# Value rows gathered by token and summed by four 32-column matmuls side by side, in place of slot by slot through diagonals

### What is the reference?

```python
def peer(x, w_q, sub_keys, u_tab, v_tab):
    ...
    q = (xt @ w_q).reshape(T, PEER_HEADS, 2, PEER_QDIM // 2)
    s = jnp.einsum('thpd,pnd->thpn', q, sub_keys, preferred_element_type=jnp.float32)
    sc, idx = lax.top_k(s, PEER_TOPK)
    cand = (sc[:, :, 0, :, None] + sc[:, :, 1, None, :]).reshape(T, PEER_HEADS, -1)
    cand_idx = (idx[:, :, 0, :, None] * N_KEYS + idx[:, :, 1, None, :]).reshape(T, PEER_HEADS, -1)
    top_sc, top_pos = lax.top_k(cand, PEER_TOPK)
    experts = jnp.take_along_axis(cand_idx, top_pos, axis=-1)
    gates = jax.nn.softmax(top_sc, axis=-1)
    ...
    def block(args):
        xb, eb, gb = args
        act = jax.nn.gelu(jnp.einsum('ted,td->te', u_tab[eb], xb), approximate=False)
        return jnp.einsum('te,ted->td', gb * act, v_tab[eb])
```

### What was edited?

The v rows of a token are gathered together: one gather takes the 128 experts of one token, one slot on each partition. For that the experts and the weights of a tile are transposed once all 8 of its heads are weighed, and the weights are laid out in `spread`, zero but for one column of each 32x32 block row. Four tokens, one in each quarter of the tile, are summed by four matmuls with 32 stationary columns, each of which writes its own 32 partitions of the output bank. The v gathers of the first tile are issued in steps 8 to 15 and those of the second tile behind the last step. A step finds two other heads in place of three, and the 16 heads left over (`late`) come behind the loop. The ring of u buffers shrinks from 10 to 6; that of v stays at 8, and is handed back in fours. ScalarE makes no diagonals. The declarations of three semaphores are left out of the diff below.

```diff
@@ -71,7 +71,9 @@
 
 
 
-    U_RING, V_RING, DIAG_RING, SCORE_RING, GATES = 10, 8, 4, 4, 4
+    U_RING, V_RING, SCORE_RING, GATES = 6, 8, 4, 4
+    QUADS = 4
+    PER_QUAD = P // QUADS
     ident, iota = consts["ident"], consts["iota"]
     w_q = st.sb("w_q", [P, KT, 2 * PEER_HEADS * P])
     keys_t = st.sb("keys_t", [P, 2, N_KEYS])
@@ -98,14 +100,17 @@
     gate_r = st.sb("gate_r", [P, GATES])
     dots = st.sb("dots", [P, GATES, TOPK])
     gelu = st.sb("gelu", [P, GATES, TOPK])
-    weight = st.sb("weight", [P, GATES, TOPK])
-    diag = st.sb("diag", [P, DIAG_RING, P])
+    expert_f = st.sb("expert_f", [P, FIRST_TILES, SLOTS])
+    weight = st.sb("weight", [P, FIRST_TILES, SLOTS])
+    expert_t = st.sb("expert_t", [P, FIRST_TILES, P], U32)
+    spread = st.sb("spread", [P, QUADS, PER_QUAD, PER_QUAD])
     norm = LayerNormBuffers(st)
     sum_all = st.sb("sum_all", [P, TILES, PEER_HEADS])
 
     q_ps = st.ps("q_ps", [P, 2, P])
     score_ps = [st.ps(f"score_ps{r}", [P, 2, N_KEYS]) for r in range(SCORE_RING)]
     y_ps = [st.ps(f"y_ps{r}", [P, HALF]) for r in range(2)]
+    turn_ps = st.ps("turn_ps", [P, 2, P])
 
     keys_in, ln_in = st.sem("keys_in"), st.sem("ln_in")
     w_q_in = [st.sem(f"w_q_in{h}") for h in range(PEER_HEADS)]
...
@@ -130,14 +137,20 @@
 
 
 
+    on_diagonals = spread[:, :, :, :].rearrange("p j c m -> p j (c m)")[:, :, ::PER_QUAD + 1]
+
     own = [(t, h) for t in range(FIRST_TILES) for h in range(PEER_HEADS)]
     dense = range(TILES - DENSE_TILES, TILES)
     others = [(t, h) for t in (*dense, *range(FIRST_TILES, TILES - DENSE_TILES)) for h in range(PEER_HEADS)]
-    each = len(others) // len(own)
-    assert each * len(own) == len(others)
+    each = 2
     batches = [own[:1]] + [own[n + 1:n + 2] + others[each * n:each * (n + 1)] for n in range(len(own))]
-    order = [head for batch in batches for head in batch]
+    late = others[each * len(own):]
+    order = [head for batch in batches for head in batch] + late
     place = {head: r for r, head in enumerate(order)}
+
+    def token_of(i):
+
+        return (i % QUADS) * PER_QUAD + i // QUADS
 
     with nc.Block() as block:
         @block.sync
@@ -158,26 +171,34 @@
 
         @block.gpsimd
         def _(pool):
-            def gather(n, s, rows, landed, table):
-                t, h = own[n]
-                at = h * TOPK + s
+            def gather(index, rows, landed, table):
                 nc.gpsimd.indirect_dma_start(
-                    rows[:, :], None, table,
-                    bass.IndirectOffsetOnAxis(ap=routes["expert"][:, t, at:at + 1], axis=0)).then_inc(landed, 16)
+                    rows[:, :], None, table, bass.IndirectOffsetOnAxis(ap=index, axis=0)).then_inc(landed, 16)
 
             def gather_u(n):
                 pool.wait_ge(routed, place[own[n]] + 1)
                 for s in range(TOPK):
                     at_least(pool, u_read, n * TOPK + s - U_RING + 1)
-                    gather(n, s, u_rows[(n * TOPK + s) % U_RING], u_in[(n * TOPK + s) % U_RING], dram["u"])
-
-            gather_u(0)
+                    at = own[n][1] * TOPK + s
+                    gather(routes["expert"][:, own[n][0], at:at + 1], u_rows[(n * TOPK + s) % U_RING],
+                           u_in[(n * TOPK + s) % U_RING], dram["u"])
+
+            def gather_v(t, i):
+
+                token = token_of(i)
+                at_least(pool, v_summed, (t * P + i) // QUADS - V_RING // QUADS + 1)
+                gather(expert_t[:, t, token:token + 1], v_rows[(t * P + i) % V_RING], v_in[(t * P + i) % V_RING], dram["v"])
+
             for n in range(len(own)):
-                if n + 1 < len(own):
-                    gather_u(n + 1)
-                for s in range(TOPK):
-                    at_least(pool, v_summed, n * TOPK + s - V_RING + 1)
-                    gather(n, s, v_rows[(n * TOPK + s) % V_RING], v_in[(n * TOPK + s) % V_RING], dram["v"])
+                gather_u(n)
+                if n >= PEER_HEADS:
+                    if n == PEER_HEADS:
+                        pool.wait_ge(experts_turned, 1)
+                    for i in range(TOPK):
+                        gather_v(0, (n - PEER_HEADS) * TOPK + i)
+            pool.wait_ge(experts_turned, 2)
+            for i in range(P):
+                gather_v(1, i)
 
         @block.tensor
         def _(pe):
@@ -198,27 +219,52 @@
                                             start=True, stop=True)
                 last.then_inc(scored, 1)
 
+            def turn_slots(t):
+
+                pe.wait_ge(weighed, (t + 1) * PEER_HEADS)
+                at_least(pe, weights_spread, t)
+                nc.tensor.transpose(turn_ps[:, 0, :], expert_f[:, t, :], ident[:, :])
+                nc.tensor.transpose(turn_ps[:, 1, :], weight[:, t, :], ident[:, :]).then_inc(slots_turned, 1)
+
+            def sum_v(t, g):
+
+                for i in range(g * QUADS, (g + 1) * QUADS):
+                    n = t * P + i
+                    pe.wait_ge(v_in[n % V_RING], n // V_RING * 16 + 16)
+                if g == 0:
+                    pe.wait_ge(weights_spread, t + 1)
+                    at_least(pe, y_read, t)
+                for c in range(2):
+                    for i in range(g * QUADS, (g + 1) * QUADS):
+                        j = i % QUADS
+                        last = nc.tensor.matmul(y_ps[c][j * PER_QUAD:(j + 1) * PER_QUAD, :], spread[:, j, g, :],
+                                                v_rows[(t * P + i) % V_RING][:, c * HALF:(c + 1) * HALF],
+                                                start=(g == 0), stop=(g == PER_QUAD - 1))
+                last.then_inc(v_summed, 1)
+
             pe.wait_ge(keys_in, 16)
             score(own[0])
             for head in batches[1]:
                 score(head)
             for n in range(len(own)):
+                if n == PEER_HEADS:
+                    turn_slots(0)
                 following = batches[n + 2] if n + 2 < len(batches) else []
-                for head in following[:2]:
+                for i, head in enumerate(following):
                     score(head)
-                if n % PEER_HEADS == 0:
-                    at_least(pe, y_read, n // PEER_HEADS)
-                for s in range(TOPK):
-                    pe.wait_ge(diag_done, n * TOPK + s + 1)
-                    pe.wait_ge(v_in[(n * TOPK + s) % V_RING], (n * TOPK + s) // V_RING * 16 + 16)
-                    for c in range(2):
-                        last = nc.tensor.matmul(y_ps[c][:, :], diag[:, s % DIAG_RING, :],
-                                                v_rows[(n * TOPK + s) % V_RING][:, c * HALF:(c + 1) * HALF],
-                                                start=(n % PEER_HEADS == 0 and s == 0),
-                                                stop=(n % PEER_HEADS == PEER_HEADS - 1 and s == TOPK - 1))
-                    last.then_inc(v_summed, 1)
-                    if s in (3, 7) and len(following) > 2 + s // 4:
-                        score(following[2 + s // 4])
+                    if n >= PEER_HEADS and i < 2:
+                        sum_v(0, (n - PEER_HEADS) * 4 + 2 * i)
+                        sum_v(0, (n - PEER_HEADS) * 4 + 2 * i + 1)
+                if n >= PEER_HEADS and len(following) < 2:
+                    for i in range(2 * len(following), 4):
+                        sum_v(0, (n - PEER_HEADS) * 4 + i)
+            for i, head in enumerate(late[:4]):
+                score(head)
+            turn_slots(1)
+            for g in range(PER_QUAD):
+                sum_v(1, g)
+                if g % 2 == 1 and 4 + g // 2 < len(late):
+                    score(late[4 + g // 2])
 
         @block.scalar
         def _(act):
@@ -247,17 +293,14 @@
                 nc.scalar.activation(gelu[:, g, :], dots[:, g, :], ACT.Gelu).then_inc(gelu_done, 1)
                 if n + 1 < len(own):
                     exponentials(n + 1)
-                if n == PEER_HEADS + 2:
-                    norm.root(nc, act, 0)
                 for head in following[:2]:
                     copy_queries(head)
-                act.wait_ge(weighed, n + 1)
-                for s in range(TOPK):
-                    at_least(act, v_summed, n * TOPK + s - DIAG_RING + 1)
-                    nc.scalar.activation(diag[:, s % DIAG_RING, :], ident[:, :], ACT.Copy,
-                                         scale=weight[:, g, s:s + 1]).then_inc(diag_done, 1)
-                    if s in (7, 11) and len(following) > 2 + (s - 4) // 4:
-                        copy_queries(following[2 + (s - 4) // 4])
+                for head in following[2:]:
+                    copy_queries(head)
+            for i, head in enumerate(late):
+                copy_queries(head)
+                if i == 5:
+                    norm.root(nc, act, 0)
             act.wait_ge(lessened, 1)
             nc.scalar.activation(routes["top"][:, FIRST_TILES:TILES, :], routes["top"][:, FIRST_TILES:TILES, :],
                                  ACT.Exp).then_inc(all_exp, 1)
```

(44 more changed lines are left out.)

### What did one profiled run look like?

One profiled execution on the slowest core, in us unless ns is written; L12 is line 12 of the kernel. 1 busy time (PEld: TensorE's weight loads), 2 busy tenths in 40 slices (PEclk: granted clock), 3 DMA queues, 4 the chain that ended last, 5 costly groups with the idle time before them and its releaser, 6 DMA issues. The chain is left out here.

```text
span 3933.6 us, 37657 instructions
## 1 busy us (share of the span) xinstructions
PE 3462.4 (88%) x12149; PEld 2028.4 (52%) x12149; DVE 2522.1 (64%) x5273; ACT 742.1 (19%) x1673; POOL 1485.9 (38%) x1296
## 2 busy tenths in 40 slices
PE   8999998886998738988888866689999999999995
PEld 3544465454666625555455545545555555555552
DVE  3210376563113489999999958857676767767677
ACT  0010354332101102221122147600000000000000
POOL 0000000000000056666666644455555555555654
PEclk9899999787998869999999977799999999999997
DMA  3010000002111378888888868999999999999995
GB/s 111 22 43 22 2 1 1 1 1 91 49 54 64 110 263 313 313 312 301 300 294 315 297 223 280 327 374 391 394 393 394 390 388 397 392 394 390 389 399 226
DMA packets 375445, 926.36 MB, mean 235 GB/s; under 512 B 29701, under 2 KB 163589, under 8 KB 375305
## 3 DMA queue, kind: packets, MB, share of 16 engines
q0 software_dynamic: 184320, 671.17, 45.6%
q1 hardware_dynamic: 190984, 253.43, 18.4%
HBM read 890.94 MB, written 33.55 MB: 235 GB/s over the span
## 5 line engine op out<-in xcount | busy, mean ns | idle before, releaser
L653 PE MATMUL experts_h_ps<-all_mix_t,experts_g_build 128*128 128x384 f32 x2048 | 683.1, 487 | 22.1 <-DMA experts_g_build<-gates_by_expert 22.1
L661 PE MATMUL experts_y_ps<-experts_g_build,experts_weighed_e 128*128 128x512 f32 x1536 | 680.2, 592 | 0.1
L164 POOL DMA_INDIRECT route_u_rows<-in_u,route_expert x256 | 299.5, 1170 | 842.3 <-DVE route_expert L322 708.3
L215 PE MATMUL route_y_ps<-route_v_rows,route_diag 128*128 128x512 f32 x1024 | 482.5, 630 | 117.4 <-DMA route_v_rows<-in_v,route_expert 117.4
L590 POOL DMA_INDIRECT experts_u_rows<-in_u,experts_expert_now x384 | 433.9, 1130 | 397.0 <-DVE experts_dots L773 282.1
L590 POOL DMA_INDIRECT experts_v_rows<-in_v,experts_expert_now x384 | 448.0, 1167 | 317.8 <-DVE experts_acc L782 216.8
L773 DVE CUSTOM_DVE_ANT_0 experts_u_rows<-experts_u_rows,experts_x_mid 128x1024 f32<-128x1024 f32 x384 | 466.7, 1223 | 141.3 <-DMA experts_u_rows<-in_u,experts_expert_now 137.0
L653 PEld LDWEIGHTS experts_h_ps<-all_mix_t,experts_g_build 128*128 128x128 f32 x2048 | 389.9, 190 | 321.7 <-issue 61.8
L782 DVE SCALAR_TENSOR_TENSOR experts_acc<-experts_v_rows,experts_weight,experts_acc 128x1024 f32<-128x1024 f32 x384 | 492.9, 1284 | 28.9 <-DMA experts_v_rows<-in_v,experts_expert_now 16.5
L661 PEld LDWEIGHTS experts_y_ps<-experts_g_build,experts_weighed_e 128*128 128x128 f32 x1536 | 291.8, 190 | 340.7 <-issue 306.1
L215 PEld LDWEIGHTS route_y_ps<-route_v_rows,route_diag 128*128 128x128 f32 x1024 | 204.3, 204 | 365.2 <-issue 364.9
(11 more groups left out here) (245 smaller groups left out, 3948.7 us busy)
## 6 DMA issues: line engine op xcount, KB each, us to landing
experts_g_build<-in_u_t SPq DMA_DIRECT2D x128, 512.0 KB, 7.2
experts_g_build<-in_v SPq DMA_DIRECT2D x128, 512.0 KB, 9.5
gates_by_expert<-experts_g_build SPq DMA_DIRECT2D x6, 4096.0 KB, 30.7
experts_g_build<-gates_by_expert SPq DMA_DIRECT2D x64, 384.0 KB, 8.2
proj_w<-in_w_in SPq DMA_DIRECT2D x6, 2048.0 KB, 7.6
merge_w_raw<-in_w_in SPq DMA_DIRECT2D x16, 512.0 KB, 5.8
route_w_q<-in_w_q SPq DMA_DIRECT2D x8, 1024.0 KB, 12.7
experts_u_rows<-in_u,experts_expert_now POOLq DMA_INDIRECT x384, 9.1
```

The lines of the kernel that those rows point to most:

```text
L164: nc.gpsimd.indirect_dma_start(rows[:, :], None, table, bass.IndirectOffsetOnAxis(ap=routes["expert"][:, t, at:at + 1], axis=0)).then_inc( ...
L215: last = nc.tensor.matmul(y_ps[c][:, :], diag[:, s % DIAG_RING, :], v_rows[(n * TOPK + s) % V_RING][:, c * HALF:(c + 1) * HALF], start=(n ...
L653: last = nc.tensor.matmul(h_ps[e % 2][:, 0:N_DENSE], u_e(e, k), x1t[:, k, DENSE_START:SEQ], start=(k == 0), stop=(k == KT - 1))
L661: last = nc.tensor.matmul(y_ps[t][c][:, :], weighed_e[e % 2][:, t * P:(t + 1) * P], v_e(e, c), start=False, stop=final)
```

### How long did it take before?

| | before |
|---|---|
| time, median of 3 runs | 3932.55 us (3928.62 to 3932.57) |
| span of the profiled execution | 3933.6 us |
| busy over the span | PE 88%, DVE 64%, ACT 19%, POOL 38% |
| 1450 to 2225 us, inside the loop of the routing stage | DVE 736 of 775 us, PE 655 us, POOL 521 us, DMA engines 0.87, 306 GB/s |
| last route found | 2252 us |
| DVE idle before the last sums of the stage | about 37 us |
| first matmul of the experts stage | 2309 us |

### What did the forecast say?

VectorE was taken to bound the loop, gathers close behind; where the gathers go decides. 368 + 432 + 211 + 10 + 4 = 1025 us against 912 before, 113 us more, gave 4046 us, 80% range 3985 to 4110 us.

### Did it help?

New time over old: 1.0463, so slower.

The changed kernel takes 4116.6 us (median of 3 runs, 4108.3 to 4116.8) against 3932.6 us before: ratio 1.0463, 95% interval 1.0444 to 1.0482, about 184 us slower. The profiled execution has a span of 4114.8 us against 3933.6 us.

A forecast was written before the change was run, and what follows sets the result against it.

The forecast's parts named there:

- The sign: Whole kernel: slower than before, chance 0.92; 113 us more, all on the path, as the experts stage waits for this one.
- term for the steps 8 to 15: Second tile's loop steps: GpSimd issues 16 u then 16 v gathers, at least 48 us; 54 us expected per step, 432 us.
- term for the steps 0 to 7: First tile's loop steps: only u gathered, VectorE needs about 46 us a step, DMA queues half empty; 368 us.
- VectorE sets the pace in the loop, TensorE matters only at the end: Loop before: VectorE busy 736 of 775 us; TensorE's sum counts only in 48 us of matmuls after the last scores.
- The 6 buffers: Steps 8 to 15: with 6 buffers, u gathers wait for dot products and land 6.2 us later; 54 us expected, at least 48.
- 128 gathers behind the loop at 1.65 us each, 211 us, and 10 us for the last landing and sum: Tail behind the loop: v gathers handed back in fours, landing 6.1 us; 211 us plus 10 us.
- 16 late topks hide in that: Behind the loop: 16 topks of 8.8 us, 141 us on VectorE, stand against the 128 v gathers' 211 us.
- About 4 us of memset and copies: VectorE in the changed stage: a few us of memset and copies on top, 4 us in the sum.
- The rival for a faster kernel: Gathers by token run at 1.25 us; steps 8 to 15 45 us, tail 160 us, kernel 3925 us; chance of faster 0.05.
- rival for a slower one: Tail: the four narrow matmuls don't overlap, TensorE bounds it, kernel nears 4130 us; no separate chance given.

### Why was the prediction wrong in its size and right in its sign?

The forecast was 4046 us with a range of 3985 to 4110 us; 4116.6 us came out, 184 us slower where 113 us were forecast. The sign and the mechanism held, but the sum was too small. The step that failed is its term for the steps 8 to 15, 432 us, where 478 us passed up to the first gather of the second tile: 25 us of the gap because each step was longer, the rest with a wait of 29 us between the tiles that was missed. The term for the steps 0 to 7 was 15 us short.

The steps meant here are those of the loop of the routing stage: the steps 0 to 7 belong to the first tile, 8 to 15 to the second.

The main cause of the outcome is that the v rows of a tile can be fetched only when all its 8 heads are weighed, so that the DMA engines run half empty early (183 GB/s over steps 1 to 6, against 306 GB/s in the loop before) and 128 gathers stand behind the loop and take 216 us, where the kernel before drained for 48 us. A pair of runs shows what it costs: with narrow matmuls, columns of the identity in place of the weights, and 10 u buffers, the kernel took 3920.6 us with v gathered in step with u, and 4062.9 us with v gathered by tile, 3.8% more (1.032 / 0.994). That difference holds the transpositions too, and the wait for the second one. The old kernel, with its wide matmuls, no transposition, and nothing but the order of gathers and heads changed, lost 4.9%. The second part is the shrinking of the u ring from 10 to 6 buffers: the changed kernel with 10 (and columns of the identity in place of the spread weights) took a ratio of 1.032 to the kernel before, not 1.0463, which is 56 us less. Against these stands the narrow form with the diagonals gone, which in the old order of gathers gains 0.6%, 24 us. So the way from the kernel before to the changed one reads 1, 0.994, 1.032, 1.0463: -24, +149 and +56 us at 3932.6 us (each ratio is good to 0.2%, some 8 us). Taken in another order the same steps have other prices. With v gathered by tile first, the way reads 1, 1.049, 1.032, 1.0463: there the narrow form, with the transpositions that go with it, gains 67 us, as TensorE with wide matmuls was busy for 286 of the 295 us of the tail, and the smaller ring takes 56 of them back. The price of the ring hangs on the order of the gathers: in the kernel before, 6 buffers in place of 10 and nothing else cost 4.1%, and with narrow matmuls and early v gathers 3.5% (1.0293 / 0.994).

Point by point:

- "VectorE sets the pace in the loop, TensorE matters only at the end": nearly right. With narrow matmuls in the old order TensorE's busy time in the loop fell from 655 to 407 us of 775 and the steps 1 to 6 stayed at 53.5 us. But of the 20 us that this stage gained, 12 arose before the last dot product, 5 of them a wait of VectorE for the first tile's sums, and 7 in the drain.
- "Steps 0 to 7 cost 46 us each, 368 us": near in the number, in part by luck. The terms given for a step, 3 x 8.8 + 16 x 1.15, make 44.8 us, not 46, so 358 us for eight. With 10 u buffers the steps 1 to 6 did take 44.8 us; the 1.6 us more in the changed kernel came with its 6 buffers, which the forecast didn't count here. From the first dot product of step 0 to that of step 8 it was 383 us, 15 more; the steps 1 to 6 took 46.4 us, step 0 took 51.6 and step 7 took 53.3 us, 6 of them a wait of VectorE for the first tile's transposition.
- "Steps 8 to 15 take 54 us, 432 us": this term was mis-sized, for two reasons. The seven steps that can be timed took 57.1 us each, so 25 us more over eight. And the wait between the tiles was missed altogether: the forecast let the second tile's gathers follow at once, but TensorE takes its instructions in order, and the transposition stood behind the last sums and four scores, so that GpSimd waited 29 us (2222.1 to 2251.3). With the transposition moved ahead the kernel took 4095.7 us, 21 us less. From the start of step 8 to the first gather of the second tile it was 478 us (1773.3 to 2251.3), 46 more than the term.
- The 6 buffers were named, as something that makes GpSimd wait for dot products, but their price was put at the few microseconds between 48 and 54. It was measured at 56 us over the whole stage, 33 of them in steps 8 to 14 (400 against 367 us), and at 4.1% in the kernel before. With 10 buffers these steps still took 52.4 us, over the 48 us that the forecast had from the gathers alone; the trace shows GpSimd waiting there for v buffers whose sums stand behind a score of TensorE, and the cause wasn't tested.
- "128 gathers behind the loop at 1.65 us each, 211 us, and 10 us for the last landing and sum": right. It was 215 us from the first issue to the last (2251.3 to 2466.4), 1.69 us each, and 10.3 us to the end of the last matmul. The 1.65 us was put, not worked out.
- "16 late topks hide in that": right; VectorE was busy for 142 of the 216 us.
- "About 4 us of memset and copies": the memset took 3.5 us, but the first dot product started at 1390.0 us as it had at 1389.5 us, so it cost nothing.
- The rival for a faster kernel, in which gathers in an almost empty queue run at 1.25 us, fell. GpSimd does issue every 1.24 us when nothing holds it, but over the tail the DMA engines stood at a share of 0.88 and 305 GB/s, the rate of the loop before, and GpSimd waited 61 us for v buffers. Which of the two holds the rate wasn't tested. The rival for a slower one, in which narrow matmuls don't overlap, fell too: they do.

Added up, the stage was 62 us longer than the forecast (1087 against 1025 us): 15 from the first steps, 46 from the later ones with the handover, 4 from the tail, less 4 for the memset. With 909 us for the kernel before in place of 912, the stretch grew by 178 us where 113 were forecast; the few microseconds left to 184 lie outside it.

### What carries over to other kernels?

Ask of a new layout what has to be complete before its first transfer can start. A transposition of a whole tile turns a steady stream of gathers into an empty stretch and a burst, and a stream that was nearly full (here a DMA share of 0.87) can't make up for the empty stretch later. A ring is to be sized by the longest pause of its reader that an in-order issuer must get past: cutting 10 buffers to 6 to make room cost 56 us here, more than the 24 us that the faster matmuls gave in the old order of gathers, and most of the 67 us that they gave in the new one. What an engine's saved time is worth depends on the order of the rest: price it in the order in which it will run. And a cheap step that another engine waits for belongs as early as its inputs allow in an in-order engine's queue.

### What did the runs show of the hardware?

Four matmuls with 32 stationary columns each, in different quarters, do run side by side: a record of them lasts 841 ns on the mean, yet 1024 of them keep TensorE busy for only 181 us, so they overlap (630 ns and 482 us for as many of the wide ones). A group of four rows of v (8 matmuls, 16 records) took 1.92 us at the full clock, and 3.63 us at a granted clock of 0.53. The windows around one such group of the changed kernel with 10 u buffers, and around one of the changed kernel:

```profile
2412.00:2414.00 2.00, 1.92 (x16) 0.50 (x16) 0.00 (x0) 0.00 (x0) 0.00 (x0) 1.00 0.00 0
```

```profile
2472.90:2476.70 3.80, 3.63 (x16) 0.68 (x16) 0.00 (x0) 0.00 (x0) 0.00 (x0) 0.53 0.00 0
```

The wide form took 48.23 us for 112 records in the drain of the kernel before, all at the full clock, so 16 records in 6.9 us; the narrow form is 6.9 / 1.92 = 3.6 times as fast. The Trainium skill, "TensorE: Matmul & The Clock Gate", section "Measured speedup vs the span model", gives 2.38 times for three column tiles; the traces agree that column tiles overlap, here four of them in float32. Less work made the engine emptier: the granted clock fell to 0.66 in the steps where TensorE only scored, and of the 64 groups of the sum in the changed kernel 22 took 1.92 us and the others 2.4 to 3.64 us. That took back part of the gain of the narrow form. Whether it cost the kernel time is not shown: in the tail GpSimd waited 61 us for buffers that these groups free.

The other surprise is how steep the price of a ring is when four in-order engines wait for each other. With 10 u buffers most steps of the kernel before took 53.5 to 55 us, with 6 they took 65 us; from the first dot product on, GpSimd's waits for dot products rose from 61 to 230 us, and VectorE's waits for scores from 5 to 145 us.
